# Two of three groups of a modulation product weighted on VectorE instead of TensorE

### What does this kernel compute?

```python
c_act = jax.nn.silu(c)
mod = c_act @ w_ada[l] + b_ada[l]
shift1, scale1, gate1, shift2, scale2, gate2 = jnp.split(mod[:, None, :], N_MOD, axis=-1)
u = rms_norm(x, g_pre_mix[l]) * (1.0 + scale1) + shift1
# token_mixer: projection, attention and RG-LRU branch, output projection
proj = u @ w_in + b_in
y_attn = sliding_window_attention(q, k, v, attn_sinks) @ w_br_attn
h = rg_lru(causal_depthwise_conv(x_lru, w_conv, b_conv), ...)
y_lru = (h * jax.nn.gelu(g_lru_branch)) @ w_br_lru
y = (sigmoid(gate_attn) * y_attn + sigmoid(gate_lru) * y_lru) @ w_mix_out
x = x + gate1 * rms_norm(y, g_post_mix[l])
u = rms_norm(x, g_pre_moe[l]) * (1.0 + scale2) + shift2
y = moe_ffn(u, ...)          # top 4 of 32 experts
x = x + gate2 * rms_norm(y, g_post_moe[l])
```

### What was edited?

Groups 1 and 2 of the modulation leave the per-step products on TensorE. For each of their loads VectorE multiplies the two k-halves of the bay (128 x 2048 each) by the matching column of `c_act` and adds them up, in place in the bays, from one load to the next (`weigh(i, half)`). After the fourth load of a group one product with a matrix of ones on TensorE sums over the partitions (`sum_modulation`), after tiles 15 and 33. The loads move from behind projection groups 3 to 10 to behind groups 0 to 7, and their bays come free by three new semaphores. `mod_group(1)` moves from behind the LRU to the first head.

```diff
-RIDE = 3
+RIDE = 0
...
-                if g >= RIDE:
+                if RIDE <= g < RIDE + 8:
                     ada(1 + (g - RIDE) // 4, (g - RIDE) % 4)
...
         def in_load(g):
-            return L_IN + g + max(0, g - RIDE)
+            return L_IN + g + min(8, max(0, g - RIDE))
+
+        ADA_LATE = [in_load(g) + 1 for g in range(RIDE, RIDE + 8)]
+
+        def used_before(n):
+            return n - sum(a < n for a in ADA_LATE)
...
                 if n >= BAYS:
-                    sp.wait_ge(load_used, n - BAYS + 1)
+                    held_by = n - BAYS
+                    if held_by not in ADA_LATE:
+                        sp.wait_ge(load_used, used_before(held_by) + 1)
+                    elif ADA_LATE.index(held_by) % 4 == 3:
+                        sp.wait_ge(mod_done, ADA_LATE.index(held_by) // 4 + 1)
+                    else:
+                        sp.wait_ge(ada_used, ADA_LATE.index(held_by) - ADA_LATE.index(held_by) // 4 + 1)
...
+            def sum_modulation(m):
+                w = bay[ADA_LATE[4 * m - 1] % BAYS]
+                pe.wait_ge(ada_summed, 4 * m)
+                if m == 2:
+                    pe.wait_ge(ri_ready, 2 * KT)
+                for j in range(4):
+                    ins = pe.matmul(bank[8 - m][32 * j:32 * j + 32, :], ones[:, 0:32], w[:, 512 * j:512 * j + 512],
+                                    start=True, stop=True, tile_position=(0, 32 * j))
+                ins.then_inc(mod_done, 1)
...
-                if (t % 4 == 3 or t == T_END - 1) and t // 4 >= RIDE:
-                    g = t // 4
-                    m, b = 1 + (g - RIDE) // 4, (g - RIDE) % 4
-                    if (m, b) == (2, 0):
-                        pe.wait_ge(ri_ready, 2 * KT)
-                    modulation(b, in_load(g) + 1, bank[8 - m])
+                if t == 15:
+                    sum_modulation(1)
+                if t == 33:
+                    sum_modulation(2)
...
+            weighed = lambda n: bay[n % BAYS][:, 0:2048]
+
+            def weigh(i, half):
+                n, b = ADA_LATE[i], i % 4
+                w = bay[n % BAYS]
+                if half == 0:
+                    v.wait_ge(bay_in[n % BAYS], 16 * (n // BAYS + 1))
+                    if b == 0:
+                        link(v.tensor_scalar(weighed(n), weighed(n), c_act[:, 0:1], None, ALU.mult))
+                    else:
+                        stt(out=weighed(n), in0=weighed(n), scalar=c_act[:, 2 * b:2 * b + 1],
+                            in1=weighed(ADA_LATE[i - 1]), op0=ALU.mult, op1=ALU.add).then_inc(ada_used, 1)
+                        v.wait_ge(ada_used, i - i // 4)
+                else:
+                    stt(out=weighed(n), in0=w[:, 2048:4096], scalar=c_act[:, 2 * b + 1:2 * b + 2],
+                        in1=weighed(n), op0=ALU.mult, op1=ALU.add).then_inc(ada_summed, 1)
+                    v.wait_ge(ada_summed, i + 1)
+
+            for i in (0, 1):
+                weigh(i, 0)
+                weigh(i, 1)
             v.wait_ge(proj_evac, T_K + 1)
...
+            weigh(2, 0)
+            weigh(2, 1)
             for k in range(KT):
+                if k == 4:
+                    weigh(3, 0)
+                    weigh(3, 1)
                 v.wait_ge(proj_evac, T_X + k)
...
                 if h >= 1:
                     normalise(h - 1)
+                if h == 0:
+                    v.wait_ge(mod_done, 1)
+                    mod_group(1, bank[7][:, :])
+                for i, at in ((4, 1), (5, 4), (6, 8), (7, 12)):
+                    if h in (at, at + 1):
+                        weigh(i, h - at)
...
-            v.wait_ge(load_used, in_load(RIDE + 3) + 2)
-            mod_group(1, bank[7][:, :])
-            v.wait_ge(load_used, in_load(RIDE + 7) + 2)
+            v.wait_ge(mod_done, 2)
             mod_group(2, bank[6][:, :])
```

More of the change, by code:

```diff
@@ L215, in hybrid_block @@
         load_used = sem("load_used")
+        ada_used = sem("ada_used")
+        ada_summed = sem("ada_summed")
+        mod_done = sem("mod_done")
         consts = sem("consts")
@@ L389, in _ @@
             for n in range(L_LRU, L_END):
-                sp.wait_ge(load_used, n + 1)
+                sp.wait_ge(load_used, used_before(n) + 1)
                 for k in (2 * (n % BAYS), 2 * (n % BAYS) + 1):
```

### What does the profiler show before the change?

The page is one execution under the profiler, slowest core; times in us unless marked ns, Lnnn a source line. Parts: engine busy times, 40 slices in busy tenths (PEclk is TensorE's granted clock), DMA queues, the critical chain, the costliest instruction groups (busy, mean ns, idle before and its releaser), DMA issues.

```text
span 1374.1 us, 27164 instructions
## 1 busy us (share of the span) xinstructions
PE 1148.2 (84%) x10639; PEld 572.9 (42%) x10639; DVE 335.7 (24%) x833; ACT 276.9 (20%) x582; POOL 46.8 (3%) x112
## 2 busy tenths in 40 slices
PE   2999999999599977686998888988677897879886
PEld 1788777784334323132343324434122342324332
DVE  2133336924421111011211212112111211212212
ACT  1116974201111111011111101111101111111112
POOL 4000001005000000000000000000000000000000
PEclk9999999999598989799999989999789999989998
DMA  9736353863489999999989998699999999999896
GB/s 311 290 130 238 124 216 123 312 248 113 152 330 391 417 418 417 418 416 415 418 335 417 416 418 327 247 417 417 417 418 417 417 416 417 417 418 384 360 417 264
DMA packets 96052, 468.97 MB, mean 341 GB/s; under 512 B 8495, under 2 KB 9753, under 8 KB 60105
## 3 DMA queue, kind: packets, MB, share of 16 engines
q1 hardware_dynamic: 93584, 465.60, 84.1%
q10 hardware_dynamic: 2024, 1.72, 0.4%
q0 software_dynamic: 368, 0.57, 0.2%
HBM read 465.76 MB, written 2.10 MB: 340 GB/s over the span
## 4 chain that ended last, share of the span: by engine, by line
PE 44%; SPq 26%; DMA 19%; DVE 6%; issue 3%; ACT 1%; ACTq 0%; POOLq 0%; POOL 0%; DVEq 0%
SPq L413 25%; DMA store<-in_w_up_dram 15%; PE gate_ps L982 12%; PE y_ps L757 10%; PE bank L1001 6%; PE y_ps L837 3%; PE y_ps L955 2%; PE y_ps L869 2%; DMA store<-in_w_down_dram 2%; DMA b_router_b<-in_b_router_dram 1%; PE y_ps L769 1%; PE bank L718 1%; PE gate_ps L990 1%; PE gate_ps L975 1%; DVE mod_add L1355 1%
## 5 line engine op out<-in xcount | busy, mean ns | idle before, releaser
L982 PE MATMUL gate_ps<-store,mod_add 128*32 128x512 f32 x3392 | 426.1, 640 | 83.1 <-DMA store<-in_w_up_dram 83.0
L982 PEld LDWEIGHTS gate_ps<-store,mod_add 128*32 128x32 f32 x3392 | 106.0, 113 | 361.6 <-issue 180.6
L1001 PE MATMUL bank<-store,mod_add 128*32 128x256 f32 x3392 | 200.5, 387 | 8.2 <-DMA store<-in_w_down_dram 8.2
L757 PE MATMUL y_ps<-store 128*128 128x256 f32 x656 | 149.3, 385 | 1.9 <-DMA store<-in_w_in_dram 1.0
L1001 PEld LDWEIGHTS bank<-store,mod_add 128*32 128x32 f32 x3392 | 104.8, 112 | 97.6 <-issue 24.3
L757 PEld LDWEIGHTS y_ps<-store 128*128 128x128 f32 x656 | 124.1, 192 | 26.9 <-issue 9.3
L1351 DVE TENSOR_SCALAR mod_add<-gate_ps 128x256 f32<-128x256 f32 x53 | 22.5, 425 | 447.9 <-PE gate_ps L982 447.9
L650 ACT ACTIVATE mod_add<-mod_add 128x256 f32<-128x256 f32 x53 | 22.1, 416 | 452.1 <-DVE mod_add L1351 452.1
L955 PE MATMUL y_ps<-pT,kz 32*128 32x256 f32 x864 | 66.9, 423 | 37.8 <-issue 24.0
L1371 DVE COPY kz<-gate_ps 128x256 f32<-128x256 f32 x53 | 22.5, 425 | 291.3 <-PE gate_ps L1010 291.3
L655 ACT ACTIVATE pT<-bank 128x256 f32<-128x256 f32 x53 | 20.4, 384 | 288.6 <-PE bank L1001 288.6
(11 more groups left out here) (314 smaller groups left out, 875.7 us busy)
## 6 DMA issues: line engine op xcount, KB each, us to landing
store<-in_w_up_dram SPq DMA_DIRECT2D x256, 1024.0 KB, 20.4
store<-in_w_down_dram SPq DMA_DIRECT2D x128, 1024.0 KB, 23.2
store<-in_w_ada_dram SPq DMA_DIRECT2D x12, 2048.0 KB, 9.8
store<-in_w_in_dram SPq DMA_DIRECT2D x10, 2048.0 KB, 8.8
store<-in_w_br_attn_dram SPq DMA_DIRECT2D x2, 2048.0 KB, 9.5
store<-in_w_br_lru_dram SPq DMA_DIRECT2D x2, 2048.0 KB, 11.9
store<-in_w_mix_out_dram SPq DMA_DIRECT2D x2, 2048.0 KB, 8.4
store<-in_x_dram SPq DMA_DIRECT2D x1, 1024.0 KB, 5.2
```

The source lines that it names most:

```text
L757: ins = pe.matmul(proj[t % 2], w[:, k, :], uT[:, k, :], start=(k == 0), stop=(k == KT - 1))
L982: ins = pe.matmul(hu[32 * c:32 * c + 32, :], xgT[:, k % 2, k // 2, :], ring[:, at, 512 * c:512 * c + 512], start=False, stop=(k == KT - 1) ...
L1001: ins = pe.matmul(dn[32 * r:32 * r + 32, 0:256], actT[:, P * b + 32 * q:P * b + 32 * q + 32], ring[:, at, D * b + 256 * r:D * b + 256 * r ...
```

### How fast was the old version?

| | |
|---|---|
| median of 3 runs | 1378.36 us (1377.72 to 1380.78) |
| profiled execution, its own time | 1375.98 us |
| its span | 1374.1 us |
| TensorE busy / VectorE busy / ScalarE busy | 1148.2 / 335.7 / 276.9 us |
| busy in 50 to 250 us: TensorE, VectorE, ScalarE | 24.4 to 24.9, 0 to 16.3, 2.4 to 23.7 of every 25 us |
| DMA over the span | 468.97 MB, mean 341 GB/s |
| DMA in 50 to 250 us | 116 to 262 GB/s in stretches of 25 us |
| TensorE's granted clock in 50 to 325 us | 1.00 |
| weight loads of expert stage (w_up) | 256 issues of 1024 KB |

### What was expected?

TensorE was taken to set the pace over the projections (40 to 250 us). Six steps of 1.85 us, less 1.85 for the sums and 1.4 for ScalarE, left 7.9 us; predicted 1370.6 us, range 1367.0 to 1374.5.

### Did it help?

The edit saved 0.66% of the run time.

The kernel after takes 1368.97 us (median of 4 runs, 1367.86 to 1370.61), the kernel before 1378.04 us (4 runs, 1377.20 to 1380.78). The ratio is 0.9934 with a 95% interval of 0.9911 to 0.9957: 9.1 us faster, with an interval of 5.9 to 12.3 us. The profiled execution after took 1368.28 us, its span is 1366.4 us, against 1375.98 and 1374.1 us.

What follows compares the result with a forecast made beforehand.

Steps and rivals of the forecast that it cites:

- TensorE time taken out of the projections: Projections, 40 to 250 us: TensorE sets the pace; eight modulation steps of 1.85 us go, 14.8 us in all.
- The two partition sums: Added on TensorE in the projections: four multiplications, half a step, each; 1.85 us in all.
- its operand just ready: At tile 15, the first partition sum should find its operand from VectorE just ready.
- a loss to ScalarE of 1.4 us: Tiles with attention and LRU gates: ScalarE nearly full, so two steps there lose about 0.7 us each.
- the gain is cut by the LRU chain: Attention branch's second half: only six steps before tile 39's root pull it forward; two, 3.7 us, become a TensorE wait.
- VectorE's work is hidden: About 35 us more on VectorE falls where it idles; eight half-steps showing in full, 19 us, would give about 1389 us.

### Why was the prediction right, and which of its steps were not?

The forecast was 1370.6 us and the time is 1369.0; forecast gain 7.8 us, measured 9.1 (5.9 to 12.3). The total holds, but two of its steps missed, in opposite directions, and that they nearly cancel is luck.

**The main cause is TensorE time taken out of the projections.** In the kernel before, TensorE sets the pace from 40 to 250 us, and each of eight modulation steps held it 1.85 us. When eight such steps, whose products nobody reads, were put back on top of the change, with its VectorE work and its loads in place, the kernel took 1378.5 us, the time before (ratio 1.0001, 0.9988 to 1.0015). The steps count in full: the six that lie before the LRU root, which ScalarE takes behind column tile 39, are worth 10.9 us, against 11.1 forecast.

**The two partition sums** were put at 1.85 us. The stretch from tile 15 to tile 39 with both sums and all eight steps took 1.86 us more than in the kernel before. On top of that the first sum waits 0.32 us for VectorE, where the forecast had its operand just ready. So the size is right, and the wait was left out.

**Missed: a loss to ScalarE of 1.4 us.** The forecast read 23.74 busy of 25 us in one window of the softmax tiles and took two steps there as only partly recoverable. Over tiles 20 to 27 ScalarE needs 50.0 us; the stretch was 55.2 us long and is 50.95 now. ScalarE went to 98% busy and was not overrun: TensorE waited for it once in these tiles, for 0.31 us. From tile 19 to tile 28 the gain was 5.66 us for three steps of 1.85, so next to nothing was lost. A window of 25 us was too short to stand for the stretch. The fear was not idle, though: in the kernel after, the chain of waits runs through ScalarE from 125.6 to 160.9 us, so a further step taken out there could be expected to bring little (no run tried it).

**Right: the gain is cut by the LRU chain.** The forecast was that the first half's root, which ScalarE takes behind tile 39, is pulled forward only by six of the eight steps, and that the other two, 3.7 us, become a wait of TensorE in the middle of the attention branch. TensorE waits 4.16 us there and waited 1.06 before: 3.1 us more, and another 0.66 us of wait is new at the start of the branch. Taking the root one tile earlier in the kernel after brought the wait down to 0.73 us and the time to 1361.6 us; the same edit in the kernel before brought 0.8 us in the trace and nothing certain in the time (1375.3 us, ratio 0.9989, 0.9973 to 1.0005). And moving the loads and steps alone, with all work still on TensorE and all eight steps ahead of the root, made that kernel slower (1381.0 us, ratio 1.0028, 1.0012 to 1.0045), with a wait of 4.15 us at the same place.

**Missed: what this wait costs beyond its length.** After 4.16 us of idle time TensorE's granted clock was 0.50 for some 3 us and the next four tiles took 15.74 us and not 14.05: 1.7 us more, on the path. When TensorE was given 3.7 us of multiplications that nobody reads in the idle time, the clock stayed at 1.00 and the tiles took 14.08 us. The Trainium skill, "TensorE: Matmul & The Clock Gate", section "Why this matters for your kernels", advises against idle gaps between bursts since they drop the array back to its lower clock; the traces agree (idle 4.14 to 4.16 us in three kernels: 15.74 us each time; idle 0.30 to 1.06 us in four kernels: 14.05 us).

**Right: VectorE's work is hidden.** VectorE is 34.2 us busier, in steps of 2.35 us. With the steps cut to 128 of their 2048 columns the first expert product came only 0.3 us earlier. (That kernel routes tokens differently, so only the part before the experts counts.) The loads, moved ahead by three groups, held no projection tile up: the one tile that waited for its load is the first, 1.07 us, and it waited 1.03 us before.

The account from tile 15 to the first expert product: 10.9 us for six steps (the first sum's wait of 0.32 us already taken off), less 1.9 us for the sums, less 1.7 us for the clock, is 7.3 us; the traces have 7.40 (275.18 us before, 267.78 after). The forecast had 11.1, less 1.85, less 1.4 for ScalarE: 7.9 us. A loss to ScalarE that did not come (1.4 us) stood in the place of a loss to the clock that was not foreseen (1.7 us).

**What stays open.** The traced gain up to the first expert product is 6.1 us, or 7.4 when tiles 0 to 3 are set equal, and the measured one is 9.1. The interval covers both, and the experts' stage varied from 995.3 to 1001.5 us between executions whose code there is the same. With the root moved the timed gain is 16.1 us (against 1377.7 us for the kernel before next to it) and the traced one 12.9; there the traced execution was the slowest of its four (1365.4 us). Whether anything but this spread is in the difference wasn't settled.

### What carries over to other kernels?

Work taken off the pacing engine counts only up to the next point where another chain joins; find that point, see which of the removed pieces lie ahead of what starts the chain, and move that start along with the change (one line here, 5 us in the trace and some 7 in the median). When the removal opens an idle gap of several us on TensorE, charge its length and a stretch at half clock behind it (here 4.15 us idle and 1.7 us more). To judge whether a nearly full engine will be overrun, add its busy time over the whole stretch and compare it with the new length, not the share of one window.

### What did the runs show of the hardware that was not expected?

- One idle stretch of 4.15 us on TensorE in the attention branch cost 1.7 us behind it (15.74 us for 64 instructions, which are 32 multiplications, and not 14.05), the same in three kernels; idle stretches of 0.30 to 1.06 us at that place cost nothing behind them.
- The clock can also fall without so long a stretch, and need not. Ahead of the first projection tile TensorE idled 1.80 us and then another 1.03 to 1.72 us; in seven of eight kernels the clock was 0.50 when the tile ran, and in one, with stretches of 1.80 and 1.05 us, it stayed at 1.00.
- So the first four projection tiles took from 14.09 us (clock at 1.00 throughout) to 17.10 us. Five kernels with the same TensorE program up to there took 15.50, 15.69, 15.78, 17.02 and 17.10 us, so this is a matter of the single execution: 1.4 us between two profiles are not to be put down to a change.
- ScalarE could be filled to 98% over 51 us, with one wait of 0.31 us for it on TensorE. More than half of that work is table loads: 21 of 1.28 us, 26.9 of its 50.0 us.
